# The fourth tile of a 31-tap convolution moved from GpSimd to VectorE

**Profile.** How to read it: one execution, slowest core, us unless ns; L and a number is a source line. 1 busy time by engine, 2 the same in 40 slices (tenths; PEclk the granted TensorE clock), 3 DMA queues, 4 the chain that set the end, 5 groups by cost and what they waited for, 6 DMA issues and landing times.

```text
span 2676.3 us, 35922 instructions
## 1 busy us (share of the span) xinstructions
PE 2441.7 (91%) x12991; PEld 2073.5 (77%) x12991; DVE 1647.1 (62%) x1798; ACT 1079.3 (40%) x1219; POOL 322.2 (12%) x429
## 2 busy tenths in 40 slices
PE   3997879999998899999898998899999898998998
PEld 2776857777887788888798996788788798976786
DVE  7887337887775654554566943645544667745545
ACT  3434334334434344444353343444344443433443
POOL 3110111101102000100006310000100026200000
PEclk9998879999998999999999997999999999998999
DMA  8994308976873455556343251556456332433554
GB/s 292 344 343 157 130 29 296 337 278 221 306 258 122 158 173 187 180 188 213 121 134 111 74 174 55 168 186 211 153 186 212 102 101 79 161 110 102 174 186 151
DMA packets 336990, 479.20 MB, mean 179 GB/s; under 512 B 19867, under 2 KB 280314, under 8 KB 336874
## 3 DMA queue, kind: packets, MB, share of 16 engines
q1 hardware_dynamic: 313114, 393.97, 44.8%
q0 software_dynamic: 23760, 83.69, 8.6%
HBM read 476.55 MB, written 1.05 MB: 178 GB/s over the span
## 4 chain that ended last, share of the span: by engine, by line
issue 44%; PE 30%; DVE 9%; DMA 6%; DVEq 5%; ACT 3%; POOL 2%; POOLq 0%; ACTq 0%; SPq 0%
PE ps L877 8%; PE ps L879 8%; PE ps L878 8%; DVEq L2016 3%; DMA probs<-in_w_ada_dram 2%; DVE w_lo L1920 2%; DMA out_sb<-in_w_ada_dram 2%; DMA spare<-in_w_ada_dram 2%; DVE diag L2427 2%; DVE mix_mem L2028 1%; ACT w_hi L1521 1%; POOL n_rstd L677 1%; DVEq L2429 1%; PE ps L1335 1%; PE ps L1061 1%
## 5 line engine op out<-in xcount | busy, mean ns | idle before, releaser
L1920 DVE TENSOR_TENSOR w_lo<-raw,w_hi 128x2048 fp32r<-128x2048 f32 (+1 forms) x368 | 825.7, 2245 | 482.6 <-ACT w_hi L1521 479.2
L1521 ACT ACTIVATE w_hi<-raw 128x2048 fp32r<-128x2048 f32 (+1 forms) x368 | 688.9, 1873 | 407.8 <-PE ps L879 367.0
L877 PE MATMUL ps<-w_hi,x_hi 128*128 128x512 f32 x1424 | 570.7, 401 | 11.6 <-DVE x_lo L1932 10.9
L879 PE MATMUL ps<-w_hi,x_lo 128*128 128x512 f32 x1424 | 559.8, 393 | 0.0
L878 PE MATMUL ps<-w_lo,x_hi 128*128 128x512 f32 x1424 | 559.0, 393 | 0.0
L877 PE MATMUL ps<-x_hi,w_hi 128*128 128x256 f32 (+1 forms) x1152 | 342.5, 297 | 29.2 <-DVE x_lo L1932 15.8
L878 PE MATMUL ps<-x_lo,w_hi 128*128 128x256 f32 (+1 forms) x1152 | 334.7, 291 | 0.0
L879 PE MATMUL ps<-x_hi,w_lo 128*128 128x256 f32 (+1 forms) x1152 | 334.4, 290 | 0.0
L877 PEld LDWEIGHTS ps<-w_hi,x_hi 128*128 128x128 f32 x1424 | 270.8, 190 | 68.5 <-issue 12.8
L879 PEld LDWEIGHTS ps<-w_hi,x_lo 128*128 128x128 f32 x1424 | 269.9, 190 | 58.4
L878 PEld LDWEIGHTS ps<-w_lo,x_hi 128*128 128x128 f32 x1424 | 270.8, 190 | 54.4 <-issue 0.7
(11 more groups left out here) (388 smaller groups left out, 2940.3 us busy)
## 6 DMA issues: line engine op xcount, KB each, us to landing
raw<-in_w_in_dram SPq DMA_DIRECT2D x96, 512.0 KB, 4.6
raw<-in_ffn_w_gate_dram SPq DMA_DIRECT2D x90, 512.0 KB, 3.9
raw<-in_ffn_w_up_dram SPq DMA_DIRECT2D x90, 512.0 KB, 4.9
raw<-in_ffn_wg_dram SPq DMA_DIRECT2D x88, 512.0 KB, 4.9
raw<-in_ffn_wu_dram SPq DMA_DIRECT2D x88, 512.0 KB, 6.3
raw<-in_ffn_wd_dram SPq DMA_DIRECT2D x80, 512.0 KB, 4.8
raw<-in_ffn_w_down_dram SPq DMA_DIRECT2D x80, 512.0 KB, 3.9
spare<-in_w_ada_dram POOLq DMA_DIRECT2D x51, 512.0 KB, 6.0
```

The lines of the kernel that those rows point to most:

```text
L877: pe.matmul(dst, wh, vh, start=start, stop=False, skip_group_check=True)
L879: return pe.matmul(dst, wl, vh, start=False, stop=stop_, skip_group_check=True)
L1521: f(w_hi[s][:, 0:n], raw[s][:, 0:n], ACT.Copy).then_inc(hi_ready, 1)
L1920: v.tensor_tensor(w_lo[s][:, 0:n], raw[s][:, 0:n], w_hi[s][:, 0:n].bitcast(F32), ALU.subtract)\
```

**Starting point.**

- median of three runs: 2666.6 us (2664.9 to 2676.21)
- the profiled execution's own time: 2677.92 us
- its span: 2676.3 us
- its mean granted TensorE clock: 0.952
- busy: TensorE / its weight loads: 2441.7 us (91%) / 2073.5 us (77%)
- busy: VectorE / ScalarE / GpSimd: 1647.1 us (62%) / 1079.3 us (40%) / 322.2 us (12%)
- VectorE's taps on the chain of waits (L2427), and the drains behind them (L2429): 2% and 1% of the span

**Task.**

```python
def conv_branch(u, glu_b, dw_w, dw_b, ln_g, ln_b, w_pw2, b_pw2):
    u = u + glu_b
    h = u[..., :CV_CHANNELS] * jax.nn.sigmoid(u[..., CV_CHANNELS:])
    h = causal_depthwise_conv(h, dw_w) + dw_b
    h = jax.nn.silu(layer_norm(h, ln_g, ln_b))
    return h @ w_pw2 + b_pw2
...
    merged = gates[:, :, 0] * y_dn + gates[:, :, 1] * y_cv + gates[:, :, 2] * y_mla
```

**Change tried.** In both layers `taps` runs over four tiles instead of three, in the same places of VectorE's program. GpSimd's loop, its temporary `ptmp` and the semaphore `cv_pool` go; the `head_power` that stood at tap 27 of the loop is kept.

```diff
-        stage, sig, ptmp = silu_g, shaped(hid[:], (2, T)), shaped(silu_g[:], (2, T))
+        stage, sig = silu_g, shaped(hid[:], (2, T))
...
-                pool.wait_ge(glu_ready, l * 2 + 2)
-                for sh in range(TAPS):
-                    j = TAPS - 1 - sh
-                    if sh == 27:
-                        head_power(call_h(l, 1), 8)
-                    for t in (3,):
-                        wcol = cols3[:, 4 * j + t:4 * j + t + 1]
-                        if sh == 0:
-                            g.tensor_tensor(conv[:, t, :], glu[:, t, :], bc(wcol, (P, T)), ALU.mult)
-                            pool.drain()
-                            g.tensor_scalar(conv[:, t, :], conv[:, t, :], cols1[:, CB_DW + t:CB_DW + t + 1], None, ALU.add)
-                        else:
-                            g.tensor_scalar(ptmp[:, 0, 0:T - sh], glu[:, t, 0:T - sh], wcol, None, ALU.mult)
-                    pool.drain()
-                    if sh:
-                        for t in (3,):
-                            g.tensor_tensor(conv[:, t, sh:T], conv[:, t, sh:T], ptmp[:, 0, 0:T - sh], ALU.add)
-                        pool.drain()
-                pool.drain().then_inc(cv_pool, 1)
+                head_power(call_h(l, 1), 8)
...
                 act.wait_ge(cv_dve, l + 1)
-                act.wait_ge(cv_pool, l + 1)
...
                     for sh in range(tap_at[0], tap_at[0] + n):
                         j = TAPS - 1 - sh
-                        for t in (0, 1, 2):
+                        for t in range(4):
                             wcol = cols3[:, 4 * j + t:4 * j + t + 1]
                             if sh == 0:
                                 v.tensor_scalar(conv[:, t, :], glu[:, t, :], wcol, cols1[:, CB_DW + t:CB_DW + t + 1],
```

More of the change, by code:

```diff
@@ L352, in block_kernel @@
         branch_free = sem("branch_free")
-        cv_pool = sem("cv_pool")
         cv_dve = sem("cv_dve")
```

**After the run.** Slower: a run takes 0.8% more time than it did.

The changed kernel takes 2691.1 us (median of four runs, 2689.4 to 2693.9), the kernel before, measured beside it, 2667.9 us: ratio 1.008, 95% interval 1.0064 to 1.0095. A second measurement, on another occasion, gave 2689.2 against 2669.7 us: 1.0075 (1.0058 to 1.0092). It is slower by some 20 us, where 9 were forecast.

The account below looks back on a forecast made before the run. VectorE was taken to set the end around each layer's convolution. Per layer 11.5 - 3 - 3 - 1 gave some 4.5 us, 9 us over two layers on 2666.6: 2675 us predicted, from 2666 to 2683.

Parts of the forecast that it names:

- One more operation per tap: In VectorE's convolution taps, behind the same drain: each added operation costs 0.37 us, 31 of them 11.5 us a layer.
- The quiet GpSimd: Without GpSimd's loop VectorE regains 3 us in ten taps and 1 us in copies, masks and weight halves, per layer.
- Waits of VectorE absorb about 3 us a layer: Taps between the triangular steps and four at 1492.82 us meet VectorE's waits for TensorE and ScalarE, absorbing about 3 us.
- the wait at 1534 us: TensorE waits for the next weight chunk's low half after the last seven taps; all 4.5 us a layer passes there.
- The strongest way to the other side: GpSimd slows VectorE more from 1418 us on; both layers end 2 to 3 us earlier, about 2661 us; no separate chance.

**Why the prediction was wrong.**

The main cause: tile 3's taps on VectorE came ahead of two things that TensorE waits for. Its waits there grew, and it also ran longer at 1.2 in place of 2.4 GHz. Take the two stretches around the convolutions, about 300 us in each layer, between two weight chunks that both kernels have. They became 18.1 us longer. TensorE's idle time in them grew by 10.8 us, its busy time for the same matmuls by 7.3 us, and its time at the lower clock from 102 to 119 us. A second trace of the changed kernel gives 12.1 and 5.2 us. So some two thirds are waiting, and the rest is clock.

- *One more operation per tap costs 0.37 us, 11.5 us a layer.* Right: the last seven taps of a layer went from 8.78 to 11.36 us, 0.37 us a tap.
- *The quiet GpSimd gives 3 us back in ten taps and 1 us beside them.* Right in kind, somewhat too large: with three tiles on VectorE and no GpSimd loop the ten taps took 13.19 instead of 15.48 us, 2.3 us. The forecast took seven later taps as its measure, at 1.25 us each, which are shorter also because they have fewer elements (from 232 a partition down, against from 252 down); the same ten taps beside an idle GpSimd take 1.32 us each. That kernel was 0.29% (some 8 us) faster than the one before, its two stretches 3.1 us shorter. The Trainium skill ("GPSIMD Engine Reference", section "Specifications") says that GpSimd shares its SBUF interfaces with VectorE, with contention for VectorE's operations that have two SBUF inputs; a tap is one, and the 1.55 against 1.32 us per tap agree.
- *Waits of VectorE absorb about 3 us a layer.* This step failed. VectorE's wait for the next weight chunk, behind the four taps that follow the state's steps, grew from 1.77 to 2.80 us in the first layer. In the second it shrank from 3.40 to 1.67 us, and in the second trace to 2.80 us only. It is a wait for TensorE. In the first layer TensorE stood idle 2.8 us (1.3 before) for the copy of the state, and then ran at a granted clock of 0.69 over 8 us where it had run at 1.00; in the second layer the kernel before had lost clock there already (0.79 over 8 us). With TensorE kept busy the same wait was 0.25 and 0.26 us: the absorption is there once the clock is. VectorE's half of the weight chunk behind the last taps, for which TensorE waits, counted from the start of the stretch, came 7.9 us later than before in the first layer (116.9 against 109.0 us) and 5.1 us later in the second (128.9 against 123.8 us), where 4.5 us were forecast. With the waits filled it came 4.8 and 0.7 us later.
- *4.5 us a layer pass to TensorE at the wait at 1534 us, and little is regained.* The wait was the right one, 1.5 us that became 5.1, and the forecast 9 us are near the 10.8 to 12.1 us of added idle time. But the sum priced a microsecond of waiting as a microsecond, and the clock stands in it at nothing. The runs show 5 to 7 us of slower matmuls on top. They don't all fall behind this wait: there the granted clock was 0.64 over 8 us, but 0.73 before.
- *The strongest way to the other side was less contention, 2661 us.* It was the wrong rival to fear. Relief is real but small beside the two waits.

The medians differ by 20 to 23 us and the stretches by 17 to 18 us; what the rest is, a few microseconds, no trace shows, and the runs of the kernel before spread over more than 10 us.

The fourth tile's operation in the taps ahead of the copy of the state alone gave 1.0005 of the kernel before, in those behind it alone 1.0019, in both 1.0075 to 1.008. Relative to the kernel with neither (0.9971), the parts cost 0.34% and 0.48%, and the whole 1.04 to 1.09%. TensorE's busy time did not rise with the first part alone (558.8 against 559.1 us), rose by 1.9 us with the second alone, and by 5.9 us (3.7 in a second trace) with both. That points to a loss of clock that belongs to the waits together, but the differences are near the noise, and it isn't shown.

With TensorE kept busy by useless products in those same waits, the changed kernel took 1.0005 of the kernel before. The waits stayed as long, and its own matmuls took 16.5 us less than in the changed kernel. That is more than the change had cost in clock: they took 9.2 us less than in the kernel before as well (548.5 against 557.7 us), with 82 us at the lower clock against 102. So filling made up for the added waiting with clock that the kernel before loses too.

The Trainium skill ("TensorE: Matmul & The Clock Gate", section "HAM oscillation — how this bites in real kernels") describes TensorE falling to half clock behind idle gaps and the work after the gap running at half rate. The filled waits agree with it: the granted clock was 1.00 over the slices of 8 us where it had been 0.69 and 0.64.

What stays open: why the kernel before, whose clock also fell behind its wait of 1.5 us (0.73 over 8 us), gained nothing from 14 useless products a layer in its own waits (1.0000). Its clock still fell there, and it spent 96 us at the lower level in place of 102. No run filled only one of the changed kernel's waits, so how the 15 us divide between them isn't shown.

**What to carry to other kernels.**

When work moves to an engine for which TensorE waits, price the growth of TensorE's waits, and then look at what its clock was behind waits of that length: here 11 to 12 us of added waiting came with 5 to 7 us of slower matmuls. Ask which of the moved operations stand ahead of something that TensorE waits for; here taps 14 and 31 were the last ahead of two such places. If such a wait can't be avoided, useless matmuls in it are worth one run, sized a little under the wait and into a bank that is overwritten next: 0.7% here, and nothing where the waits were 1.3 and 1.5 us. When they help, compare the time at the lower clock with the kernel before, since they can also win back clock that the change never cost.

**What the runs showed of the hardware that was not expected.**

144 added matmul instructions, some 16 us of TensorE's time, made the program 0.7% faster (2675.3 us, against 2689.2 and 2691.1 us), since its own matmuls then took 16.5 us less. And in the second layer of the kernel before the clock fell (0.79 over 8 us) behind waits of TensorE of only 1.3 and 0.8 us, one shortly after the other, while behind the same two waits in the first layer it stayed at 1.00.
